# Roots moved to ScalarE and the last out-projection moved ahead of the routers in a hybrid attention and expert block

**Trace summary.** How to read it: one execution, slowest core, us unless ns; L and a number is a source line. 1 busy time by engine, 2 the same in 40 slices (tenths; PEclk the granted TensorE clock), 3 DMA queues, 4 the chain that set the end, 5 groups by cost and what they waited for, 6 DMA issues and landing times.

```text
span 671.8 us, 9256 instructions
## 1 busy us (share of the span) xinstructions
PE 555.2 (83%) x3249; PEld 367.2 (55%) x3249; DVE 354.5 (53%) x870; ACT 173.6 (26%) x325; POOL 178.5 (27%) x220
## 2 busy tenths in 40 slices
PE   1659999999999886999896789998688999998800
PEld 1238865376665564566684456665455666654500
DVE  3297446468999468755776323333333334333327
ACT  4151134321325757434444100000000000000123
POOL 1061433041615003920000263333222332331100
PEclk9869999999999978999997699999999999999965
DMA  9991300259683505304219679999999999999454
GB/s 363 389 333 45 125 1 7 119 170 354 228 299 113 216 1 220 126 1 136 95 63 396 272 239 380 374 381 379 385 400 400 404 404 397 386 398 406 184 214 169
DMA packets 41044, 167.48 MB, mean 249 GB/s; under 512 B 12132, under 2 KB 12164, under 8 KB 25904
## 3 DMA queue, kind: packets, MB, share of 16 engines
q1 hardware_dynamic: 34880, 156.42, 61.7%
q0 software_dynamic: 5984, 10.57, 4.6%
q10 hardware_dynamic: 144, 0.00, 0.0%
HBM read 162.69 MB, written 12.67 MB: 261 GB/s over the span
## 4 chain that ended last, share of the span: by engine, by line
PE 64%; DMA 18%; DVE 10%; issue 4%; ACT 2%; SPq 1%; POOLq 0%; DVEq 0%; ACTq 0%
DMA region_w<-in_w_up_dram 13%; PE ps L1191 12%; PE ps L951 6%; PE ps L1108 6%; PE ps L1210 6%; PE ps L914 5%; PE ps L904 4%; PE ps L908 4%; DMA region_w<-in_w_ada_dram 4%; PE ps L1175 3%; PE ps L887 3%; PE ps L839 3%; PE ps L1134 2%; PE ps L1006 1%; PE ps L1199 1%
## 5 line engine op out<-in xcount | busy, mean ns | idle before, releaser
L1191 PE MATMUL ps<-region_w,region_y 128*64 128x256 f32 x736 | 84.2, 380 | 13.1 <-DMA region_w<-in_w_up_dram 11.4
L1191 PEld LDWEIGHTS ps<-region_w,region_y 128*64 128x64 f32 x736 | 60.7, 137 | 42.8 <-issue 20.9
L459 POOL TENSOR_TENSOR split_w<-region_w,split_w 128x512 fp32r<-128x512 f32 x40 | 52.3, 1339 | 113.2 <-ACT split_w L446 113.2
L2064 DVE TENSOR_TENSOR region_y<-region_y,ps 64x256 f32<-64x256 f32 x32 | 13.5, 423 | 119.0 <-ACT region_y L1542 119.0
L1542 ACT ACTIVATE region_y<-ps 64x256 f32<-64x256 f32 x32 | 12.1, 377 | 247.9 <-PE ps L1191 247.9
L776 POOL DMA_INDIRECT y_dram<-region_y,small x32 | 32.3, 1009 | 148.0 <-DVE region_y L2085 147.1
L1210 PE MATMUL ps<-region_w 128*64 128x512 f32 x176 | 42.6, 601 | 9.5 <-issue 8.2
L904 PE MATMUL ps<-split_w 128*128 128x512 f32 x128 | 35.3, 420 | 5.5 <-ACT split_w L1294 5.5
L914 PE MATMUL ps<-split_w 128*128 128x512 f32 x128 | 36.8, 416 | 2.8 <-DVE split_w L456 2.8
L764 POOL DMA_INDIRECT region_t<-h_dram,small x32 | 31.4, 983 | 28.1 <-POOL small L761 28.1
L951 PE MATMUL ps<-split_w 128*128 128x512 f32 x128 | 35.8, 425 | 3.6 <-DVE region_h L1789 3.6
(11 more groups left out here) (280 smaller groups left out, 970.4 us busy)
## 6 DMA issues: line engine op xcount, KB each, us to landing
region_w<-in_w_gate_dram SPq DMA_DIRECT2D x23, 1024.0 KB, 19.1
region_w<-in_w_up_dram SPq DMA_DIRECT2D x23, 1024.0 KB, 23.7
region_w<-in_w_down_dram SPq DMA_DIRECT2D x22, 1024.0 KB, 27.0
region_w<-in_w_ada_dram SPq DMA_DIRECT2D x16, 1024.0 KB, 5.3
region_w<-in_w_ada_dram SPq DMA_DIRECT2D x4, 2048.0 KB, 19.7
region_w<-in_w_in_dram SPq DMA_DIRECT2D x4, 2048.0 KB, 12.9
region_v<-in_w_down_dram SPq DMA_DIRECT2D x8, 1024.0 KB, 23.5
region_qk<-in_w_gate_dram SPq DMA_DIRECT2D x7, 1024.0 KB
```

The lines of the kernel that those rows point to most:

```text
L459: eng.tensor_tensor(lo[:, row, :], raw(w)[:, row, :], hi[:, row, :], ALU.subtract).then_inc(pchain, 1)
L1191: last = pe.matmul(ps[2 + j % 2][CAP * m:CAP * m + CAP, 0:FE], xgT[:, j % 2, k, :], (w_g, w_u)[m][:, k * FE:(k + 1) * FE], start=(k == 0), ...
```

**Timings so far.**

| what | value |
|---|---|
| median of 3 runs | 683.45 us (681.04 to 688.58) |
| profiled execution: its own time, its span | 673.64 us, 671.8 us |
| mean granted TensorE clock of it | 0.94 |
| PE busy | 555.2 us (83%) |
| DVE, ACT, POOL busy | 354.5, 173.6, 178.5 us |
| stretch 350 to 380 us: PE, DVE, ACT busy | 19.3, 20.2, 11.2 us |
| chain that ended last, by engine | PE 64%, DMA 18%, DVE 10%, issue 4%, ACT 2% |

**Reference program.**

```python
mix = jnp.concatenate([y_attn, y_rnn], axis=-1) @ w_out[l]
x = x + gate1 * rms_norm(mix, g_post_mix[l])

h2 = rms_norm(x, g_pre_ffn[l]) * (1 + scale2) + shift2
y = hierarchical_moe(h2, w_router_group[l], b_router_group[l], w_router_expert[l],
                     b_router_expert[l], w_gate[l], w_up[l], w_down[l])
x = x + gate2 * rms_norm(y, g_post_ffn[l])
```

**Patch.** ScalarE computes the square roots of the norms of all tiles in one fixed order (`ROOTS`), counted by one semaphore; VectorE's `rsqrt` by bit trick and Newton steps is gone. `attn_low(3)` no longer follows the norm of tile 0's x2. TensorE does uses 8 and 9 of the out-projection with fewer routers between; two fillers go and the last is 6 matmuls instead of 8. On VectorE `slots(1)` moves behind the norm of tile 3, and `h2T_scale(3)` ahead of `slots(2)`; the second half of tile 1's `h2T_scale` goes from VectorE to ScalarE.

```diff
--- before.py
+++ after.py
@@ -235,7 +235,6 @@
         gi_f = col(1)
         ei_f = col(2)
         half = col(1)
-        guess = col(3)
         most_tokens = col(2, I32)
         scale_col, shift_col = mod1[:, 0:KD], mod1[:, KD:2 * KD]
         assert n_small[0] <= 208 and m_at[0] <= 1280, (n_small, m_at)
@@ -331,8 +330,6 @@
         mix_root = sem("mix_root")
         x2_ready = sem("x2_ready")
         x2_sq = sem("x2_sq")
-        x2_var = sem("x2_var")
-        x2_root = sem("x2_root")
         inv_ready = sem("inv_ready")
         h2_ready = sem("h2_ready")
         h2_stored = sem("h2_stored")
@@ -404,6 +401,7 @@
         ADA_TURNS = ((0,), (1,), (2, 3), (4,), (5, 6), (7,), (8, 9), (10,), (11,), (12,), (13, 14), (15,))
 
         LAST_MIX = 10
+        ROOTS = (("mix", 0), ("mix", 1), ("x2", 0), ("mix", 2), ("x2", 1), ("x2", 2), ("mix", 3), ("x2", 3))
         xg_third = region_x[:, 3072:3584]
 
         def xg_value(c):
@@ -1136,24 +1134,22 @@
             pe.wait_ge(nmax_ready, 2 * len(PAIRS))
             pe.wait_ge(probT_even, len(PAIRS))
             pe.wait_ge(probT_odd, len(PAIRS))
-            tokens_T(0)
             mix_pass(8, "A")
             mix_pass(8, "B")
+            mix_pass(8, "C")
+            tokens_T(0)
+            mix_pass(9, "A")
+            mix_pass(9, "B")
             router(0)
-            mix_pass(8, "C")
-            mix_pass(9, "A")
             tokens_T(1)
-            mix_pass(9, "B")
+            mix_pass(9, "C")
+            positions(0)
             router(1)
-            positions(0)
-            mix_pass(9, "C")
             tokens_T(2)
             to_table(0)
-            keep_busy(3, 2)
             router(2)
             positions(1)
             to_table(1)
-            keep_busy(3, 3)
             tokens_T(3)
             positions(2)
             router(3)
@@ -1164,7 +1160,7 @@
             for t in range(NT):
                 last = pe.matmul(ps[6][:, 0:NE], ones_b[:], chosen[:, t, :], start=(t == 0), stop=(t == NT - 1))
             last.then_inc(pos_mm, 1)
-            keep_busy(5, 8)
+            keep_busy(5, 6)
 
             def rows_T(e, j, turn):
                 pe.wait_ge(gathered[j], turn * 16 + 16)
@@ -1453,6 +1449,10 @@
                                           scale=scale_col[:, k:k + 1], bias=shift_col[:, k:k + 1])
                 last.then_inc(h2T_out, 1)
 
+            def root(what, t):
+                act.wait_ge(mix_var, ROOTS.index((what, t)) + 1)
+                act.activation(rstd[:, t:t + 1], ssq[:, t:t + 1], ACT.Sqrt).then_inc(mix_root, 1)
+
             for i in range(len(PAIRS) + 2):
                 if i in (9, 11, 13):
                     raw_copy((i - 9) // 4, (i - 9) % 4 // 2)
@@ -1461,6 +1461,7 @@
                     raw_square(1)
                 if i == 17:
                     raw_copy(2, 0)
+                    root("mix", 1)
                 if i == 3:
                     gelu_sq(2)
                 if i < len(PAIRS):
@@ -1495,17 +1496,20 @@
                     attn_halves((i - 3) // 4)
                 if i == 15:
                     raw_square(0)
+                if i == 16:
+                    root("mix", 0)
                 if i == 17:
                     x2_square(0, 2)
-            scale_row(0)
             attn_halves(NT - 1)
             raw_copy(2, 1)
             raw_square(2)
+            root("x2", 0)
+            scale_row(0)
+            x2_square(1, 3)
+            root("mix", 2)
+            root("x2", 1)
+            scale_row(1)
             h2T_scale(0, 0)
-            x2_square(1, 3)
-            act.wait_ge(mix_var, 1)
-            act.activation(rstd[:, 2:3], ssq[:, 2:3], ACT.Sqrt).then_inc(mix_root, 1)
-            scale_row(1)
 
             def last_square(n):
                 act.wait_ge(mix_done, 9 + n)
@@ -1515,18 +1519,16 @@
 
             last_square(0)
             x2_square(2, 3)
+            root("x2", 2)
+            scale_row(2)
             h2T_scale(1, 0)
-            act.wait_ge(x2_var, 3)
-            act.activation(rstd[:, 2:3], ssq[:, 2:3], ACT.Sqrt).then_inc(x2_root, 1)
-            scale_row(2)
+            h2T_scale(1, 1)
             last_square(1)
-            act.wait_ge(mix_var, 2)
-            act.activation(rstd[:, 3:4], ssq[:, 3:4], ACT.Sqrt).then_inc(mix_root, 1)
+            root("mix", 3)
             h2T_scale(2, 0)
             h2T_scale(2, 1)
             x2_square(3, 5)
-            act.wait_ge(x2_var, 4)
-            act.activation(rstd[:, 3:4], ssq[:, 3:4], ACT.Sqrt).then_inc(x2_root, 1)
+            root("x2", 3)
             scale_row(3)
             h2T_scale(3, 0)
 
@@ -1842,29 +1844,9 @@
                 dve.wait_ge(attn_hi, t + 1)
                 dve.tensor_tensor(lo, out, hi, ALU.subtract).then_inc(attn_out, 1)
 
-            def rsqrt(v, y):
-
-                half_v, a = guess[:, 0:1], guess[:, 1:2]
-                yi = y.bitcast(I32)
-                tick(dve.tensor_scalar(half_v, v, -0.5, None, ALU.mult))
-                link(dve.tensor_single_scalar(yi, v.bitcast(I32), 1, ALU.arith_shift_right))
-                link(dve.tensor_scalar(yi, yi, -1.0, 1597463007.0, ALU.mult, ALU.add))
-                for _ in range(3):
-                    link(dve.tensor_tensor(a, y, y, ALU.mult))
-                    link(dve.tensor_scalar(a, a, half_v, 1.5, ALU.mult, ALU.add))
-                    link(dve.tensor_tensor(y, y, a, ALU.mult))
-
             def variance(t):
 
                 return dve.tensor_scalar(ssq[:, t:t + 1], ssq[:, t:t + 1], 1.0 / D, EPS, ALU.mult, ALU.add)
-
-            def post_mix_early(t):
-
-                one = slice(t, t + 1)
-                dve.wait_ge(mix_sq, t + 1)
-                link(variance(t))
-                rsqrt(ssq[:, one], rstd[:, one])
-                add_mix(t)
 
             def add_mix(t):
 
@@ -1882,17 +1864,10 @@
                     settle()
                 dve.tensor_tensor(x2[:, t, :], x2[:, t, :], u, ALU.add).then_inc(x2_ready, 1)
 
-            def x2_norm_early(t):
-
-                dve.wait_ge(x2_sq, t + 1)
-                link(variance(t))
-                rsqrt(ssq[:, t:t + 1], rstd[:, t:t + 1])
-                dve.engine_nop().then_inc(inv_ready, 1)
-
             def raw_var(t):
 
-                if t == 2:
-                    dve.wait_ge(mix_sq, 3)
+                if t < NT - 1:
+                    dve.wait_ge(mix_sq, t + 1)
                 else:
                     dve.wait_ge(mix_sq, 5)
                     link(dve.tensor_tensor(ssq[:, t:t + 1], pssq[:, 0:1], pssq[:, 1:2], ALU.add))
@@ -1900,20 +1875,18 @@
 
             def raw_add(t):
 
-                dve.wait_ge(mix_root, t - 1)
+                dve.wait_ge(mix_root, ROOTS.index(("mix", t)) + 1)
                 link(dve.reciprocal(rstd[:, t:t + 1], rstd[:, t:t + 1]))
                 add_mix(t)
 
             def x2_variance(t):
 
                 dve.wait_ge(x2_sq, t + 1)
-                if t == 2:
-                    dve.sem_inc(x2_var, 2)
-                variance(t).then_inc(x2_var, 1)
+                variance(t).then_inc(mix_var, 1)
 
             def x2_inverse(t):
 
-                dve.wait_ge(x2_root, t - 1)
+                dve.wait_ge(mix_root, ROOTS.index(("x2", t)) + 1)
                 dve.reciprocal(rstd[:, t:t + 1], rstd[:, t:t + 1]).then_inc(inv_ready, 1)
 
             def h2T_scale(t):
@@ -1943,6 +1916,8 @@
                     attn_low(i // 4 - 1)
                 if i in (14, 15):
                     add_low(i - 14)
+                if i == 16:
+                    raw_var(0)
                 if 1 <= i <= len(PAIRS):
                     normalise(i - 1)
                 if i == 3:
@@ -1971,10 +1946,10 @@
                     gelu_gate(3)
                     gated(3)
                 if i == 16:
-                    post_mix_early(0)
+                    raw_var(1)
+                    raw_add(0)
                 if i == 17:
-                    x2_norm_early(0)
-                    post_mix_early(1)
+                    raw_add(1)
             attn_low(NT - 1)
 
             def choose(t):
@@ -2020,27 +1995,29 @@
             tick(dve.memset(group8, TAKEN))
             settle()
             dve.wait_ge(setup, 7)
+            x2_variance(0)
+            x2_inverse(0)
             raw_var(2)
+            x2_variance(1)
+            x2_inverse(1)
+            raw_add(2)
             h2T_scale(0)
-            raw_add(2)
-            x2_norm_early(1)
+            x2_variance(2)
+            x2_inverse(2)
             dve.wait_ge(router_loaded, 64)
             choose(0)
-            x2_variance(2)
-            h2T_scale(1)
-            x2_inverse(2)
             slots(0)
-            choose(1)
             raw_var(3)
             raw_add(3)
-            slots(1)
+            choose(1)
             x2_variance(3)
             x2_inverse(3)
             dve.wait_ge(inv_ready, NT)
             dve.tensor_scalar(rows_u[:, 3, 512:D], x2[:, 3, 512:D], rstd[:, 3:4], None, ALU.mult).then_inc(h2_ready, 1)
```

(3 more changed lines are left out.)

**Forecast.** A chain of hand-overs between TensorE, VectorE and ScalarE was taken as the bound. Experts start 8.2 us earlier (6.5, including 3.9, plus 1.7), less 1.5 for hand-overs: 683.45 - 8.2 + 1.5 = 676.8 us, range 672 to 684.

**Outcome.** The kernel now needs 1.3% less time.

Over all runs beside it (20 of each kernel) the changed kernel takes 671.77 us (663.58 to 681.3), the kernel before 680.48 us (674.46 to 688.58). The ratio is 0.9868 (95% interval 0.9838 to 0.9898): 9.0 us less (6.9 to 11.0). The three runs that the prediction started from had a median of 683.45 us; the kernel's own over 20 runs is 3.0 us lower. The two profiled executions took 673.64 and 667.25 us, 6.4 us apart and so less than the medians and the ratio say; the part on the prediction comes back to this.

What follows compares the result with a forecast made beforehand.

Steps and rivals of the forecast that it cites:

- the first step: Ahead of tile 3's out-projection: TensorE's 2.23 us idle and router(1)'s 1.71 us leave the path; about 3.9 us earlier.
- The roots: Bit-trick roots leave VectorE's way, so TensorE's 2.23 us idle ahead of tile 3's out-projection should go; part of 3.9 us.
- The middle fillers: Without 4.57 us of filler, tile 3's transposes wait for slots(1) and to_table(1), until about 360: 6.5 us earlier in all.
- The last filler: Ahead of the experts, beyond the gather's landing: four passes less, 2.3 us at the mean, taken as 1.7.
- The discount: On the experts' start, 8.2 us earlier: 1.5 us taken off for new hand-overs not seen.
- The slow case: Without filler TensorE stays at 1.2 GHz into experts; choose(0) and x2 norms collide: near 690 us; over 1% slower, 0.09.

Runs made afterwards that it cites:

- late prefetch: Changed kernel with the weight prefetch released by tile 3's x2 instead of the end of its out-projection, 5.5 us later: 672.56 us, ratio 0.9907.
- eight roots on VectorE: Changed kernel with the roots of all four tiles by bit trick on VectorE, orders and fillers as changed: 679.85 us, ratio 1.0003 to the kernel before.

**Why the prediction was wrong in its range and partly in its sum.**

**What made the kernel 9.0 us faster.** The joint reordering of TensorE, VectorE and ScalarE starts tile 3's out-projection 3.3 us earlier, with no idle time ahead of it, and ends it 6.0 us earlier, and the whole chain of router, choice and table behind it is done 7.0 us earlier (TensorE's last filler, right behind that chain, starts at 371.00 instead of 378.20 us, in executions that stood 0.2 us apart at the last part of tile 2's projection). With it the weight load that the first gather of tokens releases comes 7.1 us earlier (376.31 instead of 383.45 us), and from that load to the end the eight kernels with the prefetch in its place take 288.4 to 289.8 us, whatever their lists. With the four moved roots put back on VectorE and all orders as changed, the ratio to the kernel before stayed at 0.9860 (0.9868 as changed); with TensorE's new order and fillers alone it was 1.0094, and with TensorE's old order in the changed kernel 1.0026. The order is the cause: TensorE's list together with those of VectorE and ScalarE. The lists of VectorE and ScalarE weren't changed one without the other.

**How the 9.0 us are made up is known only in part.** The last filler, two matmuls shorter, lets the experts start another 2.3 us earlier, 9.3 us in all. That this equals the 9.0 us looks like a full account, but the traces speak against it, though not finally. From the last part of tile 2's projection to the end the profiled executions take 342.6 us before and 336.4 us after, 6.2 us less. With the long fillers put back into the changed kernel it is 336.0 us, though the experts start 2.2 us later than without them, and with the fillers alone cut in the kernel before it is 344.0 us, though the experts start 2.1 us earlier than before. So in the traces the last filler brings nothing at the end. The ratio's interval is 6.9 to 11.0 us, and there is one trace of each kernel. The profiled execution of the kernel before took 673.64 us, less than any of its 20 other runs (674.46 and more), so it may be short by some 2 us in this stretch too; that isn't shown, and where the 2.8 us between 6.2 and 9.0 come from stays open.

**Direction and mechanism of the first step: right; its size was too small.** The prediction said that the idle 2.23 us ahead of tile 3's pass would go and that one router, 1.71 us, would leave the path of its projection: 3.9 us. Measured 6.0 us. In these two executions 1.7 us of the surplus is TensorE's clock: from 335 to 340 us, behind the idle time, it was 0.66 before and 1.00 after, and the 16 matmuls of the first half's parts A and B took 5.3 us (334.44 to 339.78) before and 3.6 us (330.97 to 334.60) after. But the kernel before with nothing but its fillers cut had the same idle time, 2.21 us, kept the clock at 1.00 and did these 16 in 3.8 us (331.80 to 335.57); its projection ended only 0.5 us earlier than before, as TensorE then waited 0.61 us for VectorE ahead of a router. So the clock alone is worth some 0.5 us, and what gives the rest isn't separated.

**The roots: wrong.** It gave VectorE's freed time as what brings the low half of tile 3, the last input of its out-projection, forward. With the four moved roots put back on VectorE, the pass still started 1.95 us behind the start of the last part of tile 2's projection (1.94 in the changed kernel, 5.23 before). What held the low half back was its place in the lists: on VectorE it stood behind the norm of tile 0's x2 and was begun at 333.70 us, on ScalarE its high half stood behind tile 0's scaled row and was begun at 329.81 us; in the changed kernel they are begun at 329.78 and 329.15 us. The four roots mostly fit into VectorE's idle time: with them back the table was done 1.2 us later. Which of the moves within the lists of VectorE and ScalarE does how much wasn't tried.

**The middle fillers: wrong.** It took the 4.57 us of filler between the rows of tile 3 and their transposes as a cost, with an unchanged chain behind. The transposes did come earlier, 8.6 us in the changed kernel (6.5 forecast), but the chain from them to the last filler grew from 11.6 to 13.2 us. With the filler edits alone the transposes came 3.3 us earlier and the last filler started 0.5 us later: VectorE's choice for tile 2, 3.3 us, had run at the same time as that filler, and without it two routers took 3.63 us each at the lower clock, instead of 2.27 and 1.97. With the fillers put back into the changed kernel its last filler started 0.4 us earlier.

**The last filler: 1.7 us forecast, 2.3 us measured at the experts' start** (2.6 us in the other two pairs of kernels that differ by it), and nothing of it seen at the end, as said above. It stands behind the table, and the first gather and the load that it releases don't wait for it.

**The discount: it had a place in the traces, for another reason than was given.** From 8.2 us at the experts' start the prediction took off 1.5 us for hand-overs unseen. In the profiled pair 3.1 us are lost behind the experts' start, in the clock and in the stream of weights: the 32 gate and up passes of the first expert take 5.36 instead of 3.67 us (granted clock 0.72 from 380 to 386 us, where before it was 1.00 from 388 to 394 us), and what is left of the lead, 7.8 us at the first refill of the ring, is 6.5 us at the last load of gate weights. The prediction's own sentence that the stream moves along by 6.5 us or a little more fits these rows (7.1 us at the load behind the first gather) and was the better forecast of the trace. By the ratios (each 1 less the ratio, times 680.5 us) this can't be decided. With the experts 9.3 us earlier (as changed) the time fell by 9.0 us, with 7.8 (four roots back) by 9.5, with 7.1 (fillers back) by 6.7, with 7.0 (late prefetch) by 6.3, with 2.1 (filler edits alone) by 1.6; with 1.0 (eight roots on VectorE) it rose by 0.2, with 0.1 (TensorE's old order) by 1.8, and with 8.0 us later (TensorE's new order and fillers alone) by 6.4 us. Each is known to 2 to 4 us either way. All eight agree within that with the experts' start; they agree with the stretch to the end as well if the kernel before is taken 2 to 4 us longer there than in its one trace, and not without that.

**The range.** It ended at 672 us and the median was 671.77. Two errors point the same way: a gain of 9.0 us where 6.7 was forecast, and a starting value, 683.45 us from three runs, that was 3.0 us above the kernel's median over 20. The measured ratio on the starting value gives 674.4 us, inside the range. The term of the sum that was most too small is the first, 3.9 us for tile 3's projection, which measured 6.0.

**The slow case** had the routers' delay and the lower clock give back more than was won. Both effects exist, two of the four routers cost 1.4 and 1.7 us more and the first expert's passes 1.7 us, but they stay below the gain.

**What to carry to other kernels.**

A filler, or any work that nobody waits for, is only a cost on the path if the engines behind it are idle meanwhile: look at what the other engines do in that time before its length is taken as a saving. An earlier start of the last stage is worth only what that stage's own limit lets through: follow the lead from point to point down to the end, here 9.5 us at the experts' start, 7.8 at the first refill of the ring, 6.5 at the last load of gate weights and 6.4 at the end, before it is called the gain. Where several engines each work through a fixed list, reordering one list doesn't bring its share of the gain of reordering all; here TensorE's list alone (with its fillers) cost 0.9%, and the other two alone brought no measured gain. And an undo has to put back exactly what was there: the run that moved four roots too many pointed to the wrong cause.

**What the runs showed of the hardware.**

A router of 16 short passes takes 1.87 to 1.98 us at the upper clock and 3.63 us at the lower one. With the middle fillers put back into the changed kernel the granted clock was 0.95 from 350 to 360 us and 0.74 from 360 to 370 us (0.50 to 0.58 without them), and its last two routers took 1.87 and 1.98 us; the last filler started 0.4 us earlier than without them, so their cost was nil. A GpSimd gather that met the weight stream at 415 GB/s took 7.50 us to land; with 54 GB/s on the queues (372.8 to 376.3 us in the changed kernel) it took 3.5 us. ScalarE's change to the root's table costs 1.28 us once (at 317.34 us in the changed kernel; at 335.82 us before). VectorE waits 1.39 us there for the root, but starts the sum behind it at 319.07 us, 1 us earlier than before (320.05); the Trainium skill, page "ScalarE: Activation LUTs", section "What ACT_TABLE_LOAD costs", gives about 1283 ns for the load, and the trace agrees.
